# The fourth chunk's inverse in the other half of the partitions, six of its sets beside a set of another chunk

**Profile.** The page is one execution under the profiler, slowest core; times in us unless marked ns, Lnnn a source line. Parts: engine busy times, 40 slices in busy tenths (PEclk is TensorE's granted clock), DMA queues, the critical chain, the costliest instruction groups (busy, mean ns, idle before and its releaser), DMA issues.

```text
span 1357.9 us, 29952 instructions
## 1 busy us (share of the span) xinstructions
PE 1332.1 (98%) x12482; PEld 1253.4 (92%) x12482; DVE 963.3 (71%) x1965; ACT 350.1 (26%) x812; POOL 27.8 (2%) x34
## 2 busy tenths in 40 slices
PE   9999999999999999999898999999999999999997
PEld 7999889999999997888887999999999779999997
DVE  4897467447885557768655799996685566999965
ACT  2261202251000032242332233341111432333311
POOL 0040000000002000000000000000000000000000
PEclk9999999999999999999999999999999999999999
DMA  9444244246444431331000444444544114444551
GB/s 370 177 151 161 109 149 177 75 161 235 160 175 167 166 146 71 116 129 59 4 4 9 155 156 156 157 171 171 186 156 156 63 49 143 160 177 157 183 182 72
DMA packets 57136, 190.76 MB, mean 140 GB/s; under 512 B 9232, under 2 KB 11536, under 8 KB 56752
## 3 DMA queue, kind: packets, MB, share of 16 engines
q1 hardware_dynamic: 50768, 180.93, 36.7%
q10 hardware_dynamic: 6240, 7.97, 1.8%
HBM read 187.82 MB, written 1.05 MB: 139 GB/s over the span
## 4 chain that ended last, share of the span: by engine, by line
PE 88%; DVE 8%; ACT 3%; issue 1%; DMA 1%; DVEq 0%; ACTq 0%; PEldq 0%
PE ps L2143 70%; PE ps L929 16%; PE ps L1029 2%; DVE arena L1900 1%; DMA arena<-in_x_t 1%; DVE arena L982 1%; DVE arena L980 0%; ACT arena L1507 0%; DVE arena L985 0%; DVE arena L1888 0%; DVE arena L1703 0%; ACT arena L2496 0%; DVE arena L983 0%; DVE arena L991 0%; DVE arena L990 0%
## 5 line engine op out<-in xcount | busy, mean ns | idle before, releaser
L2143 PE MATMUL ps<-arena,ring 128*128 128x128 f32 (+6 forms) x3584 | 570.0, 308 | 3.6 <-DMA ring<-in_stream 1.3
L2143 PEld LDWEIGHTS ps<-arena,ring 128*128 128x128 f32 x3584 | 501.7, 191 | 42.8 <-issue 5.5
L2143 PE MATMUL ps<-arena 128*128 128x128 f32 (+13 forms) x5102 | 494.0, 264 | 7.0 <-ACT arena L1507 2.4
L2143 PEld LDWEIGHTS ps<-arena 128*128 128x128 f32 (+5 forms) x5102 | 450.1, 170 | 25.7 <-issue 9.5
L980 DVE TENSOR_TENSOR arena<-ring 128x512 f32<-128x512 f32 x132 | 91.4, 693 | 95.9 <-PE ps L2143 95.4
L929 PE MATMUL ps<-arena 128*128 128x136 f32 (+1 forms) x1216 | 151.0, 277 | 0.0
L954 ACT COPY arena<-ps 128x128 f32<-128x128 f32 (+2 forms) x104 | 27.7, 267 | 466.9 <-PE ps L2143 405.9
L929 PEld LDWEIGHTS ps<-arena 128*128 128x128 f32 x1216 | 144.3, 190 | 0.1
L929 PE MATMUL ps<-arena,ring 128*128 128x136 f32 (+1 forms) x912 | 116.4, 277 | 1.0 <-DVE arena L993 1.0
L929 PEld LDWEIGHTS ps<-arena,ring 128*128 128x128 f32 x912 | 110.0, 190 | 1.8 <-DVE arena L993 1.4
L982 DVE TENSOR_TENSOR arena<-arena,ring 128x512 f32<-128x512 f32 x132 | 92.9, 703 | 4.6
(11 more groups left out here) (290 smaller groups left out, 968.3 us busy)
## 6 DMA issues: line engine op xcount, KB each, us to landing
ring<-in_stream SPq DMA_DIRECT2D x342, 512.0 KB, 3.9
consts<-in_consts ACTq DMA_DIRECT2D x1, 1420.0 KB, 12.1
arena<-in_mem_t ACTq DMA_DIRECT2D x1, 1024.0 KB, 7.4
res<-in_x_t ACTq DMA_DIRECT2D x1, 1024.0 KB, 17.1
out_t<-arena SPq DMA_DIRECT2D x4, 256.0 KB, 2.5
arena<-in_x_t ACTq DMA_DIRECT2D x3, 256.0 KB, 6.1
arena<-in_g ACTq DMA_DIRECT2D x1, 640.0 KB, 6.0
arena<-in_w ACTq DMA_DIRECT2D x2, 256.0 KB, 4.7
```

What stands on the lines that cost most here:

```text
L2143: return nc.tensor.matmul(out, lhs, rhs, start=start, stop=stop)
```

**Old kernel.**

- time, median of 3 runs: 1359.53 us (1359.45 to 1359.92)
- the profiled execution: time, span: 1359.75 us, 1357.9 us
- busy in the span: TensorE, its weight loads: 1332.1 us (98%), 1253.4 us (92%)
- busy in the span: VectorE, ScalarE: 963.3 us (71%), 350.1 us (26%)
- granted TensorE clock, as a share of full speed: 0.999
- chain that ended last: TensorE, VectorE, ScalarE: 88%, 8%, 3%

**Computes.**

```python
def step(S, inp):
    r_t, w_t, k_t, v_t, a_t, b_t = inp
    sa = jnp.einsum('bhij,bhj->bhi', S, a_t)
    S = (S * w_t[:, :, None, :] + sa[..., None] * b_t[:, :, None, :]
         + v_t[..., None] * k_t[:, :, None, :])
    return S, jnp.einsum('bhij,bhj->bhi', S, r_t)

S0 = jnp.zeros((bsz, N_HEADS, HEAD_DIM, HEAD_DIM), f32)
_, y = lax.scan(step, S0, seq)
```

**Patch.** Chunk 3 is `CROSSED`: its growing inverse lies, for each head, in the other half of the partitions than before as one operand (`tmt`) and in `ysb` and the right-hand side, so that its products have their operands in one half and their results in the other. Its transposes need their input in the other half too, and ScalarE writes that as a second copy from PSUM, `tm_crossed`, in two instructions of 64 partitions, one for each half; the transposes of chunk 3 wait for it. Six sets of chunk 3 are issued head by head between those of a set of chunk 2 or 4 (`y_beside`, `u_beside`), after the waits of both. The order of the sets on the other engines is kept.

```diff
-        y_act = Steps(sem("y_act"), "squared_a:4 inv_a:1 squared_b:1 inv_b:1")
+        y_act = Steps(sem("y_act"), "t_crossed:4 squared_a:4 inv_a:1 squared_b:1 inv_b:1")
...
+        tm_crossed = arena[:, head_at + 2 * P:head_at + 2 * P + KT * CH]
+        assert head_at + 2 * P + KT * CH <= width
...
+        CROSSED = 3
+        def side(c, q):
+            return 1 - q % 2 if c == CROSSED else q % 2
...
                 for n, (q, p) in enumerate(heads):
-                    r, cols_of = (HALF if c else EARLY)[q % 2], (at if c else early)(q, p)
-                    last = mm(ps[r, 2 * (c % 2), cols_of], tmt[c][r, cols_of],
-                              const("ident64")[r, 0:CH if c else CH // 2], n < 2, n >= 14)
+                    last = turned_first(c, n, q, p)
                 last.then_inc(u_ready[c % 2], 1)
 
+            def turned_first(c, n, q, p):
+                rows, cols_of = HALF if c else EARLY, (at if c else early)(q, p)
+                r = rows[side(c, q)]
+                return mm(ps[rows[q % 2], 2 * (c % 2), cols_of], tmt[c][r, cols_of],
+                          const("ident64")[r, 0:CH if c else CH // 2], n < 2, n >= 14)
+
+            def y_of(c, m, q, p):
+                bank = 2 * (c % 2) + 1
+                if c == 0:
+                    r = EARLY[q % 2]
+                    return mm(ps[r, bank, early(q, p)], gram[c][r, q, p, 0:CH // 2], tm[0][r, early(q, p)])
+                if m == CH // 2:
+                    r = EARLY[q % 2]
+                    return mm(ps[LATE[side(c, q)], bank, early(q, p)], gram[c][r, q, p, CH // 2:CH],
+                              tm[c % 2][r, early(q, p)])
+                r = HALF[q % 2]
+                return mm(ps[HALF[side(c, q)], bank, at(q, p)], gram[c][r, q, p, 0:CH], tm[c % 2][r, at(q, p)])
+
             def grow_y(c, m):
-                li = LEVELS.index(m)
-                pe.wait_ge(t_kept[c % 2], past(c, 0) + li + 1)
+                pe.wait_ge(t_kept[c % 2], past(c, 0) + LEVELS.index(m) + 1)
                 for q, p in heads:
-                    r = HALF[q % 2]
-                    if c == 0:
-                        r = EARLY[q % 2]
-                        last = mm(ps[r, 1, early(q, p)], gram[c][r, q, p, 0:CH // 2], tm[0][r, early(q, p)])
-                    elif m == CH // 2:
-                        r = EARLY[q % 2]
-                        last = mm(ps[LATE[q % 2], 2 * (c % 2) + 1, early(q, p)], gram[c][r, q, p, CH // 2:CH],
-                                  tm[c % 2][r, early(q, p)])
-                    else:
-                        last = mm(ps[r, 2 * (c % 2) + 1, at(q, p)], gram[c][r, q, p, 0:CH], tm[c % 2][r, at(q, p)])
+                    last = y_of(c, m, q, p)
                 last.then_inc(y_ready[c % 2], 1)
 
-            def grow_u(c, m):
+            def u_wanted(c, m):
                 li = LEVELS.index(m)
                 pe.wait_ge(y_masked[c % 2], past(c, 0) + li + 1)
                 if li:
                     pe.wait_ge(t_turned[c % 2], past(c, 0) + li)
+
+            def u_of(c, m, q, p):
+                bank = 2 * (c % 2)
+                if m == CH // 2:
+                    r = LATE[side(c, q)]
+                    return mm(ps[EARLY[side(c, q)], bank, early(q, p)], ysb[c % 2][r, early(q, p)],
+                              tmt[c][r, late(q, p)])
+                if c == 0:
+                    r, cols_of = EARLY[q % 2], early(q, p)
+                    if m == levels_of(c)[-1]:
+                        return mm(ps[r, bank, cols_of], ysb[0][r, cols_of], tmt[c][r, cols_of])
+                    return add_on(ps[r, bank, cols_of], tmt[c][r, cols_of], ysb[0][r, cols_of])
+                r = HALF[side(c, q)]
+                return add_on(ps[HALF[q % 2], bank, at(q, p)], tmt[c][r, at(q, p)], ysb[c % 2][r, at(q, p)])
+
+            def grow_u(c, m):
+                u_wanted(c, m)
                 for q, p in heads:
-                    r, cols_of = (HALF if c else EARLY)[q % 2], (at if c else early)(q, p)
-                    out = ps[r, 2 * (c % 2), cols_of]
-                    if m == CH // 2:
-                        r = LATE[q % 2]
-                        last = mm(ps[EARLY[q % 2], 2 * (c % 2), early(q, p)], ysb[c % 2][r, early(q, p)],
-                                  tmt[c][r, late(q, p)])
-                    elif m == levels_of(c)[-1]:
-                        last = mm(out, ysb[0][r, cols_of], tmt[c][r, cols_of])
-                    else:
-                        last = add_on(out, tmt[c][r, cols_of], ysb[c % 2][r, cols_of])
+                    last = u_of(c, m, q, p)
                 last.then_inc(u_ready[c % 2], 1)
+
+            def y_beside(c, m, d, o):
+                for x, level in ((c, m), (d, o)):
+                    pe.wait_ge(t_kept[x % 2], past(x, 0) + LEVELS.index(level) + 1)
+                for q, p in heads:
+                    last_c = y_of(c, m, q, p)
+                    last_d = y_of(d, o, q, p)
+                last_c.then_inc(y_ready[c % 2], 1)
+                last_d.then_inc(y_ready[d % 2], 1)
+
+            def u_beside(c, m, d, o):
+                u_wanted(c, m)
+                u_wanted(d, o)
+                for q, p in heads:
+                    last_c = u_of(c, m, q, p)
+                    last_d = u_of(d, o, q, p)
+                last_c.then_inc(u_ready[c % 2], 1)
+                last_d.then_inc(u_ready[d % 2], 1)
...
             def keys(c):
...
                     s_ = HALF[1 - q % 2]
-                    last = mm(ps[HALF[q % 2], 6 + p, rhs_at(q)], gram[c][s_, q, p, 0:CH], uv[c % 2][s_, q, p, :],
-                              q < 2, q >= KT - 2)
+                    last = mm(ps[HALF[side(c, q)], 6 + p, rhs_at(q)], gram[c][s_, q, p, 0:CH],
+                              uv[c % 2][s_, q, p, :], q < 2, q >= KT - 2)
...
             def recall(c):
...
                 for q, p in heads:
-                    last = add_on(ps[HALF[q % 2], 6 + p, rhs_at(q)], ar[HALF[p], 0, q, toks(c)],
+                    last = add_on(ps[HALF[side(c, q)], 6 + p, rhs_at(q)], ar[HALF[p], 0, q, toks(c)],
                                   states[(c - 1) % 2][HALF[p], q, :])
...
             def solve(c):
...
                 for q, p in heads:
-                    r = HALF[q % 2]
-                    last = mm(ps[r, 4, at(q, p)], tmt[c][r, at(q, p)], rhs_[r, p, rhs_at(q)])
+                    r = HALF[side(c, q)]
+                    last = mm(ps[HALF[q % 2], 4, at(q, p)], tmt[c][r, at(q, p)], rhs_[r, p, rhs_at(q)])
                 last.then_inc(uu_ready, 1)
...
             solve(0)
             flip(3)
             grow_u(2, 4)
-            grow_y(2, 8)
-            grow_y(3, 2)
+            y_beside(2, 8, 3, 2)
             gain(0)
             answer(0)
-            grow_u(2, 8)
-            grow_u(3, 2)
+            u_beside(2, 8, 3, 2)
             turn(1)
             grow_y(2, 16)
             keys(1)
             grow_y(3, 4)
             recall(1)
-            grow_u(2, 16)
-            grow_u(3, 4)
-            grow_y(2, 32)
-            grow_y(3, 8)
+            u_beside(2, 16, 3, 4)
+            y_beside(2, 32, 3, 8)
             solve(1)
-            grow_u(2, 32)
-            grow_u(3, 8)
+            u_beside(2, 32, 3, 8)
             gain(1)
             answer(1)
...
             recall(2)
-            grow_u(4, 2)
-            grow_u(3, 32)
+            u_beside(4, 2, 3, 32)
             grow_y(4, 4)
...
             def keep(c, m=1):
...
                 cp(part(tm[c % 2]), part(ps[:, 2 * (c % 2), :])).then_inc(t_kept[c % 2], 1)
+                if c == CROSSED and m > 1:
+                    if past(c, 0) + li > 1:
+                        act.wait_ge(t_turned[1], past(c, 0) + li - 1)
+                    for half in range(2):
+                        last = cp(tm_crossed[HALF[1 - half], :], ps[HALF[half], 2, :])
+                    last.then_inc(y_act.sem, 1)
...
             def first(c):
...
-                    last = tt(tmt[c][HALF[half], :].rearrange("p (i a j) -> p i a j", i=KT // 2, a=2),
+                    last = tt(tmt[c][HALF[side(c, half)], :].rearrange("p (i a j) -> p i a j", i=KT // 2, a=2),
...
             def grow_u(c, m):
...
-                if m != levels_of(c)[-1]:
+                if m != levels_of(c)[-1] and c == CROSSED:
+                    y_act.wait(dve, "t_crossed", li + 1)
+                    v.transpose(tmt[c], tm_crossed).then_inc(t_turned[1], 1)
+                elif m != levels_of(c)[-1]:
                     dve.wait_ge(t_kept[c % 2], past(c, 0) + li + 2)
```

**Outcome.** Change in run time: +1.8%.

| kernel | median, us | range, us (runs) | ratio to before, 95% interval |
|---|---|---|---|
| before | 1359.49 | 1359.42 to 1359.92 (4) | |
| after | 1384.41 | 1383.69 to 1385.64 (4) | 1.0184 [1.0171, 1.0197] |

The change made the kernel 24.9 us slower, far outside the range of the prediction.

The account below looks back on a forecast made before the run. It took TensorE to bound the stretch (busy 33.54 of 33.98 us); 3.8 us of work saved against about 4.4 us of new waiting gave +0.6 us, so 1360.1 us, range 1357.8 to 1362.0.

Parts of the forecast that it names:

- its sum: Over the stretch of the six pairs: 3.8 us of TensorE work saved, about 4.4 us of new waiting, +0.6 us.
- A full pair: Two 64x64 sets in different quadrants: about 1.15 us for both, saving about 0.85 us in each of three pairs.
- The step that failed: The three pairs with a 32x32 set (0.58 us) were each to save about 0.4 us of TensorE work.
- The way to slower that was named: If a pair's quadrants do not overlap, 3.8 us unsaved, copies remain: about 1363.5 us; slower by over 0.2% had chance 0.08.
- The extra copies: ScalarE copies two halves across after each of four keeps of chunk 3: 0.6 us each, 1.2 us four times.
- keys of chunk 1: This set, already waiting 0.34 us for ScalarE's copies, was put at 678.0 instead of 678.35 despite the pairs' 1.7 us saving.
- 3.8 us saved: TensorE work removed by the six pairs: about 0.85 us for each of three full, 0.4 us for each other.
- 4.4 us of new waiting: Waiting added in the stretch, as ScalarE's crossing copies delay chunk 3's transposes and what stands behind them on VectorE.

**Why the prediction was wrong.**

The prediction said 1360.1 us, no change, with 1357.8 to 1362.0 us as its range; the kernel took 1384.41 us against 1359.49 us. "The stretch" below is the one from y(2, 8) with y(3, 2) to grow_u(4, 4), in which all six pairs lie; the prediction named its ends as flip(3) and the fourth level of the last chunk, and its sum does not depend on that. A full pair is one of two 64x64 sets, an unlike pair one with a 32x32 set.

**The main cause.** Three of the six pairs put a set of 32x32 products head by head between 64x64 products, so the tile size changed 31 times within a pair, and TensorE did not overlap the work on the two sides of a change. Each change cost 0.17 to 0.18 us at full clock. A round of one product of each size takes 0.43 us instead of the 0.10 us that the two products cost in sets of their own. With these three pairs alone issued set after set, and all the rest of the change kept, the kernel took 1359.10 us; with them head by head but all products issued at one size, 1360.24 us; with them head by head in a kernel that crosses nothing, 1387.21 us in one run. Before took 1359.76 us beside these. So the change of size is enough, and nothing else in the change is needed. The Trainium skill's page "TensorEngine Tiling (Array Packing)", under Key Properties, says that changing the tiling mode, not just the tile, drains TensorE. The traces here agree and put 0.17 to 0.18 us on it, which the page does not.

**The clock added to it.** In the trace after, the granted clock fell from 1.00 to 0.50 (from 2.4 to 1.2 GHz) in the first of these pairs, and once more in the third; a round then took 0.64 us. The sets behind a pair ran at half clock as well, for instance 1.79 us for the 32 loads of gain(1), a set that carries the state, where it took 1.01 us before. The stretch was 25.7 us longer than with the unlike pairs set after set (59.75 against 34.05 us). At 0.173 us for each of the 3 x 30 = 90 further changes, the changes alone make 15.6 us; the remaining 10.1 us is an estimate of what the lower clock took. Counted by rounds instead, 16 rounds of 0.43 us against 1.6 us for the two sets apart, three pairs make 15.9 us. No run held the clock up while the sizes alternated head by head, so this split is worked out and not measured by itself. That the fall follows from the alternation is shown only so far: it came in both kernels that alternate head by head and, by their mean clocks, not in the runs with the unlike pairs set after set or with one size. The Trainium skill's page "TensorE: Matmul & The Clock Gate", Part 1, has the clock follow how busy the array has been. Here the busy column of the profile, in which the ends of matmuls are modelled, read 2.00 of 2.00 us where the clock fell, so that column did not warn of it.

**The step that failed** is the sentence that a pair with a 32x32 set saves 0.4 us, because such a set takes 0.58 us and its pair about as long as a full pair. Instead of saving 0.4 us, such a pair took 16 rounds of 0.43 us, 6.9 us at full clock, where its two sets apart take about 1.6 us (0.58 + 0.98). The price of a set was read from a row in which all 32 instructions have the same tile size, and was carried over to an order in which no two neighbouring products have. Nothing in the trace before alternates sizes like that, so the price of a change had to be asked for as a term of its own: 31 changes a pair. That trace does show the price once a set, at the seam between two sets of unlike size:

```profile
697.95 1.03 PEld L2143 LDWEIGHTS ps<-arena 64*64 64x64 f32 x32
698.89 1.03 PEld L1029 LDWEIGHTS ps<-arena 64*64 64x64 f32 x32
699.98 0.58 PEld L2143 LDWEIGHTS ps<-arena 32*32 32x32 f32 x32
```

The second set has the size of the first and starts 0.09 us before the first one's loads end; the third has another size and starts 0.06 us after the second one's end. The difference of 0.15 us is small beside the length of a set, but 31 x 0.15 us is 4.7 us a pair, an estimate that the prediction could have made from this trace.

The way to slower that was named, quadrants that do not overlap, put its time at 1363.5 us (its own terms, 1360.1 and 3.8, add up to 1363.9) and was also not what happened: in the three full pairs the quadrants did overlap.

**What held.** A full pair took 1.02 us for 64 loads instead of 1.95 us. The extra copies, two at a time, took 1.17 us behind each of four copies of chunk 3, and keys of chunk 1 then waited 1.56 us instead of 0.34 us for ScalarE. The kernel that the prediction had in mind, six overlapping pairs, is the one with a single tile size, and it took 1360.24 us beside 1359.76 us before, a ratio of 1.0003 [0.9994, 1.0013], where the prediction had summed 0.6 us more: its TensorE worked 2.9 us less in the stretch (30.61 against 33.54 us), and the stretch still grew by 1.0 us (34.96 against 33.98 us), because TensorE was idle for 4.35 us of it instead of 0.44 us, mostly in waits for ScalarE. That its sum fits this kernel is in part luck: it had 3.8 us saved and 4.4 us of new waiting, measured were 2.9 and 3.9 us, and the two misses nearly cancel. With the three unlike pairs set after set the stretch was as long as before, 34.05 us, and the time not to be told from before (0.9994 [0.9985, 1.0004]).

**What to carry to other kernels.**

Keep TensorE products of one tile size together: here two sets of 64x64 products in different quadrants, head by head, took 1.02 us instead of 1.95 us, but every change between 64x64 and 32x32 cost 0.17 to 0.18 us, more than the products themselves. When small products must stand between larger ones, issue them over the larger block, if the added rows are zero or unread: the pair here took 1.05 us instead of 16 rounds of 0.43 us, 6.9 us. Issuing the two sizes set after set did as well (1359.10 us against 1360.24 us), and neither was faster than before by more than the noise: the copies and waits that the crossing added ate what the overlapping pairs saved. Read the price of an instruction only from a row whose neighbours look like those it will have, and look at the seams between sets for prices that a set's length hides.

**What the runs showed of the hardware that was not expected.**

A change between 32x32 and 64x64 products cost 0.17 to 0.18 us of TensorE at a clock of 1.00. A round of one product of each size took 0.43 us both where the two lay in different quadrants and where they lay in the same one.

A stream of such changes, at full clock 20 or 21 matmuls in 2 us with PE shown as 100% busy, went with a fall of the granted clock from 1.00 to 0.50 in the first and in the third unlike pair, and the second ran at 0.50 from its start. With 7 changes a pair the clock read 1.00 throughout the stretch in the profiled execution; in three of the eight runs of that kernel the mean granted clock of the whole execution was lower, 0.995 instead of 0.998, and the time 3 to 5 us longer.
